# Loading the first attention unit and the constants during the projections, and making lambda inside the attention's program

**Trace summary.** How to read it: one execution, slowest core, us unless ns; L and a number is a source line. 1 busy time by engine, 2 the same in 40 slices (tenths; PEclk the granted TensorE clock), 3 DMA queues, 4 the chain that set the end, 5 groups by cost and what they waited for, 6 DMA issues and landing times. The chain is left out here.

```text
span 3425.6 us, 57118 instructions
## 1 busy us (share of the span) xinstructions
PE 3079.3 (90%) x20083; PEld 2587.5 (76%) x20083; DVE 2648.1 (77%) x6155; ACT 1193.3 (35%) x2244; POOL 1260.7 (37%) x1184
## 2 busy tenths in 40 slices
PE   6999589898388987675899999999999999999998
PEld 5788345555266665675799998989999999989897
DVE  6545356453079997996798988989898989889898
ACT  5544244554133331796222221313222222313131
POOL 0000123233000000001465656565566656565654
PEclk9999899999699997898899999999999999999999
DMA  4312689997688846278999999999999999999997
GB/s 154 122 66 77 211 315 373 347 351 269 234 301 305 294 154 215 81 215 286 351 350 340 349 347 357 340 362 342 342 353 336 359 348 346 347 347 345 350 349 263
DMA packets 397648, 992.98 MB, mean 290 GB/s; under 512 B 36914, under 2 KB 163763, under 8 KB 394099
## 3 DMA queue, kind: packets, MB, share of 16 engines
q0 software_dynamic: 147040, 595.54, 47.7%
q1 hardware_dynamic: 248034, 383.50, 32.3%
q10 hardware_dynamic: 2368, 11.54, 0.9%
HBM read 911.53 MB, written 146.41 MB: 309 GB/s over the span
## 5 line engine op out<-in xcount | busy, mean ns | idle before, releaser
L1990 PE MATMUL banks<-x_hi,u_hi 128*128 128x320 f32 x2048 | 635.1, 310 | 39.6 <-ACT gelu L2122 30.4
L1990 PE MATMUL banks<-x_lo,u_hi 128*128 128x320 f32 x2048 | 634.8, 310 | 0.0
L1990 PE MATMUL banks<-x_hi,u_lo 128*128 128x320 f32 x2048 | 634.8, 310 | 0.0
L1951 POOL DMA_INDIRECT uv_row<-in_v_rows,expert_tok x384 | 492.3, 1282 | 355.2 <-DVE y_tok_space L2182 245.4
L1951 POOL DMA_INDIRECT uv_row<-in_u_rows,expert_tok x384 | 499.9, 1302 | 319.4 <-DVE dots L2156 219.5
L2182 DVE SCALAR_TENSOR_TENSOR y_tok_space<-uv_row,share,y_tok_space 128x1024 f32<-128x1024 f32 x415 | 533.1, 1285 | 2.5 <-DMA uv_row<-in_v_rows,expert_tok 0.3
L2156 DVE CUSTOM_DVE_ANT_0 uv_row<-uv_row,x_tok 128x1024 f32<-128x1024 f32 x416 | 507.8, 1224 | 0.8 <-issue 0.7
L2007 PE MATMUL banks<-v_hi,coef_hi 128*128 128x512 f32 x1280 | 499.2, 390 | 5.1 <-issue 5.1
L2007 PE MATMUL banks<-v_lo,coef_hi 128*128 128x512 f32 x1280 | 499.0, 390 | 0.0
L2007 PE MATMUL banks<-v_hi,coef_lo 128*128 128x512 f32 x1280 | 498.6, 390 | 0.0
L1990 PEld LDWEIGHTS banks<-x_hi,u_hi 128*128 128x128 f32 x2048 | 386.3, 189 | 41.2 <-issue 30.6
(11 more groups left out here) (255 smaller groups left out, 5191.9 us busy)
## 6 DMA issues: line engine op xcount, KB each, us to landing
keys_ps<-in_cache_k SPq DMA_DIRECT2D x256, 256.0 KB, 7.1
values_ps<-in_cache_v POOLq DMA_DIRECT2D x256, 256.0 KB, 6.2
uv_raw<-in_u SPq DMA_DIRECT2D x128, 512.0 KB, 6.8
uv_raw<-in_v SPq DMA_DIRECT2D x128, 512.0 KB, 6.8
scratch_gates<-stage SPq DMA_DIRECT2D x10, 4096.0 KB, 30.5
gates<-scratch_gates SPq DMA_DIRECT2D x128, 320.0 KB, 6.1
out_win_k_out<-in_state_k POOLq DMA_DIRECT2D x8, 4088.0 KB, 14.3
out_win_v_out<-in_state_v POOLq DMA_DIRECT2D x8, 4088.0 KB, 26.5
```

What stands on the lines that cost most here:

```text
L1951: pool.indirect_dma_start(out=rows[n % ROWS][:, :], out_offset=None, in_=io["u_rows" if kind == "u" else "v_rows"], in_offset=bass.Indirec ...
L1990: ins = nc.tensor.matmul(bank[:, c, 0:CH], u[r][a][:, k * P:(k + 1) * P], x2[b][:, k, c * CH:(c + 1) * CH], start=(k == 0 and a == b), sto ...
```

**Starting point.**

- time, median of three (lowest to highest): 3426.48 us (3424.6 to 3427.77)
- the profiled execution's own time: 3427.22 us
- its span: 3425.6 us
- PE busy: 3079.3 us (90%)
- DVE busy: 2648.1 us (77%)
- ACT busy: 1193.3 us (35%)
- POOL busy: 1260.7 us (37%)
- last matmul of the projections starts: 360.53 us
- first matmul of the attention starts: 383.93 us
- PE busy, 372 to 400 us: 12.07 of 28 us
- granted TensorE clock, 372 to 400 us: 0.56 of full speed

**Reference program.**

```python
lam = (jnp.exp(jnp.sum(lambda_q1[l] * lambda_k1[l]))
       - jnp.exp(jnp.sum(lambda_q2[l] * lambda_k2[l])) + lam_init)
qa, ka, va, qb, kb, vb = project(hp, norm1_g[l], w_in[l], qnorm_a[l], knorm_a[l], qnorm_b[l], knorm_b[l])
oa = diff_attn_prompt(qa, ka, va, lam)
ob = dilated_prompt(qb, kb, vb)
...
oa = diff_attn_sample(qa, ka, va, cache_a_k[l], cache_a_v[l], page_table, lam)

def diff_weights(s, lam):
    p = jax.nn.softmax(s, axis=-1)
    return p[:, 0] - lam * p[:, 1]
```

**Change tried.** Ten tiles (the buffers of unit 0, the samples' new queries and keys, two constants, the page table, lambda's vectors) and four semaphores now live across both programs. At the start of the fifth segment of the projections SyncE issues their loads; those that read what the projections made wait for its stores. Lambda's program is gone: VectorE and ScalarE make the column in the attention's program, and on VectorE the first two tiles' biased scores now stand ahead of the setup of the samples' query blocks.

```diff
+AHEAD_AT = 4
-def project(nc, io, sems, ident, bank):
+def project(nc, io, sems, ident, bank, ahead):
...
+                if c == AHEAD_AT:
+                    load_inputs_ahead(sp, io, *ahead)
+                    for slot in range(3):
+                        sp.wait_ge(h_stored[slot], stores(V, V[0] + 1, 0, slot))
+                        sp.wait_ge(qkT_stored[slot], stores(QK, V[0] + 1, 0, slot))
+                    load_made_ahead(sp, io, *ahead)
                 tiles(sp, c, store, lambda half: load_w(c + 2) if half and c + 2 < NSEG else None)
...
-def lambda_column(nc, io, sems, out):
...
+def load_inputs_ahead(sp, io, space, loaded):
+
+    sp.dma_start(space["pages"][:, :], io["page_table"]).then_inc(loaded["pages"], 16)
+    sp.dma_start(space["lams"][:, :, :, :].rearrange("p a b d -> p (a b) d"),
+                 io["lams"].partition_broadcast(P)).then_inc(loaded["lams"], 16)
+    sp.dma_start(space["second"][:, :], io["second_map"]).then_inc(loaded["consts"], 16)
+    sp.dma_start(space["sel"][:, :, :], io["sel_a"]).then_inc(loaded["consts"], 16)
+    sp.dma_start(space["strip"][:, 0, :], io["strips"][0, :, :]).then_inc(loaded["unit"], 16)
+
+
+def load_made_ahead(sp, io, space, loaded):
+
+    sp.dma_start(space["q"][:, :], io["qkT"][0, :, 0:SEQ]).then_inc(loaded["unit"], 16)
+    sp.dma_start(space["k"][:, :], io["qkT"][4, :, 0:SEQ]).then_inc(loaded["unit"], 16)
+    sp.dma_start(space["v"][:, :, :], io["va"][0:SEQ, 0:P].rearrange("(j p) e -> p j e", p=P)).then_inc(loaded["unit"], 16)
+    sp.dma_start(space["qs"][:, :, :], io["qkT"][0:4, :, SEQ:NT].rearrange("h p t -> p h t")).then_inc(loaded["consts"], 16)
+    sp.dma_start(space["kn"][:, :, :], io["qkT"][4:8, :, SEQ:NT].rearrange("h p t -> p h t")).then_inc(loaded["consts"], 16)
...
-            sp.dma_start(pages[:, :], io["page_table"]).then_inc(pages_loaded, 16)
-            load_unit(0)
-            sp.dma_start(qs[:, :, :], io["qkT"][0:4, :, SEQ:NT].rearrange("h p t -> p h t")).then_inc(consts_loaded, 16)
-            sp.dma_start(kn[:, :, :], io["qkT"][4:8, :, SEQ:NT].rearrange("h p t -> p h t")).then_inc(consts_loaded, 16)
-            sp.dma_start(second[:, :], io["second_map"]).then_inc(consts_loaded, 16)
-            sp.dma_start(sel[:, :, :], io["sel_a"]).then_inc(consts_loaded, 16)
             sp.wait_ge(pages_loaded, 16)
...
+            dve.wait_ge(lams_loaded, 16)
+            nc.vector.tensor_tensor(prod[:, :, :], lams[:, :, 0, :], lams[:, :, 1, :], ALU.mult).then_inc(lam_step, 1)
+            dve.wait_ge(lam_step, 1)
+            nc.vector.tensor_reduce(dots[:, :], prod[:, :, :], AX_X, ALU.add).then_inc(dots_ready, 1)
+            for n in range(2):
+                bias_scores(n, 0)
+                bias_scores(n, 1)
+            dve.wait_ge(lam_exps_ready, 1)
+            nc.vector.tensor_tensor(diff[:, :], lam_exps[:, 1:2], lam_exps[:, 0:1], ALU.subtract).then_inc(lam_step, 1)
+            dve.wait_ge(lam_step, 2)
+            nc.vector.tensor_scalar(neg_lam, diff[:, :], -LAM_INIT, None, ALU.add).then_inc(lam_step, 1)
             nc.vector.memset(q_all[:, :, :, :], 0.0).then_inc(setup, 1)
             dve.wait_ge(consts_loaded, 64)
             dve.wait_ge(setup, 1)
+            dve.wait_ge(lam_step, 3)
...
             dve.wait_ge(setup, 11)
-            for n in range(2):
-                bias_scores(n, 0)
-                bias_scores(n, 1)
             combine(0)
...
             act.dma_start(bias[:, :], io["bias_a"]).then_inc(bias_loaded, 16)
+            act.wait_ge(dots_ready, 1)
+            nc.scalar.activation(lam_exps[:, :], dots[:, :], ACT.Exp).then_inc(lam_exps_ready, 1)
...
         phase(load_constants, ident)
-        phase(project, ident, bank)
-        phase(lambda_column, neg_lam)
-        phase(attend_both, ident, bank, neg_lam)
+        with ExitStack() as held:
+            ahead = first_unit(held, nc)
+            phase(project, ident, bank, ahead)
+            phase(attend_both, ident, bank, neg_lam, ahead, signals=list(ahead[1].values()))
```

More of the change, by code:

```diff
@@ new lines, in first_unit, with sb, sem @@
+def first_unit(ctx, nc):
+    def sb(name, shape, dt=F32):
+        return ctx.enter_context(nc.sbuf_tensor(f"{name}_ps", shape, dt))
+    def sem(name):
+        return nc.alloc_semaphore(name=f"{name}_ps")
+    space = {"q": sb("q0", [P, SEQ]), "k": sb("k0", [P, SEQ]), "v": sb("v0", [P, SEQ // P, P]),
+             "strip": sb("strip0", [P, 2, SEQ]), "qs": sb("q_new", [P, 4, NS]), "kn": sb("k_new", [P, 4, NS]),
+             "second": sb("second_map", [P, 1]), "sel": sb("sel", [P, 4, DQ]), "pages": sb("pages", [1, DB * PAGES], I32),
+             "lams": sb("lams", [P, 2, 2, HD])}
+    loaded = {"unit": sem("unit_loaded0"), "consts": sem("consts_loaded"), "pages": sem("pages_loaded"), "lams": sem("lams_loaded")}
+    return space, loaded
@@ L452, with attend_both @@
 PR = P // 4
 C_A = PAGES // 4
-def attend_both(nc, io, sems, ident, bank, neg_lam):
+def attend_both(nc, io, sems, ident, bank, neg_lam, ahead):
     with ExitStack() as ctx:
@@ L491, in attend_both @@
             rden_steps.append(rden_steps[-1] + (3 if is_a(n) else 1))
[L493 to L496, removed]
+        first, first_loaded = ahead
+        q = [first["q"], sb("q1", [P, SEQ])]
+        k = [first["k"], sb("k1", [P, SEQ])]
+        v = [first["v"], sb("v1", [P, QT, P])]
+        strip = [first["strip"], sb("strip1", [P, 2, SEQ])]
+        lams, prod = first["lams"], sb("lam_prod", [P, 2, HD])
+        dots, lam_exps, diff = sb("lam_dots", [P, 2]), sb("lam_exps", [P, 2]), sb("lam_diff", [P, 1])
         e = sb("exps", [P, 3, 2, SEQ])
@@ L512, in attend_both @@
         v_new = sb("v_new", [DQ, SEG])
-        qs = sb("q_new", [P, 4, NS])
-        kn = sb("k_new", [P, 4, NS])
+        qs, kn = first["qs"], first["kn"]
         q_all = sb("q_blocks_all", [P, DB, 4, PR])
         kd = sb("k_new_batch", [P, 2, 4, DQ])
-        pages = sb("pages", [1, DB * PAGES], I32)
+        pages = first["pages"]
         mins = sb("mins", [P, C_A + 1])
@@ L522, in attend_both @@
         rvec = sb("past_scale", [P, 1])
-        second = sb("second_map", [P, 1])
+        second = first["second"]
         coef = sb("coef", [P, 1])
-        sel = sb("sel", [P, 4, DQ])
+        sel = first["sel"]
         o_rows = sb("past_o_rows", [P, P])
         os_ = sb("past_o", [DQ, SEG])
-        loaded = [sem(f"unit_loaded{u}") for u in range(2)]
+        loaded = [first_loaded["unit"], sem("unit_loaded1")]
+        lams_loaded, lam_step = first_loaded["lams"], sem("lam_step")
+        dots_ready, lam_exps_ready = sem("lam_dots_ready"), sem("lam_exps_ready")
         s_in_psum = sem("s_in_psum")
@@ L539, in attend_both @@
         o_stored = [sem(f"o_stored{r}") for r in range(OUT)]
-        pages_loaded = sem("pages_loaded")
-        consts_loaded = sem("consts_loaded")
+        pages_loaded, consts_loaded = first_loaded["pages"], first_loaded["consts"]
         bias_loaded = sem("bias_loaded")
@@ L2264, in build, with phase @@
         neg_lam = ctx.enter_context(nc.sbuf_tensor("neg_lambda", [P, 1], F32))[:, :]
-        def phase(run, *args):
-            own = []
+        def phase(run, *args, signals=()):
+            own = list(signals)
             def sems(name):
```

**Effect.** Change in run time: -0.56%.

| | before | changed |
|---|---|---|
| time, median (lowest to highest) | 3426.48 us (3422.32 to 3427.77, 5 runs) | 3406.81 us (3404.93 to 3408.39, 5 runs) |
| span of the profiled execution | 3425.6 us | 3405.1 us |

The ratio is 0.9944, 95% interval 0.9933 to 0.9956: 19.7 us less, some 4 us more than the 15.5 us forecast.

The account below looks back on a forecast made before the run. The prediction took the kernel around the change to be bound by a chain of handovers, not by work. Its sum was 3426.5 - 18.9 (earlier scores) + 3.4 (setup) = 3411.0 us, range 3404 to 3419.

Parts of the forecast that it names:

- The attention starts about where lambda's program did: Gap after the projections: first scores move from 383.93 to about 365 us, 18.9 us off in the sum.
- The held issuing queue costs the projections nothing, likeliest: In the projections: loads hold the issuing queue some 12 us once, costing 0 to 3 us, likeliest none.
- No new wait at the first past scores: Behind the first scores: cache keys start as much earlier, 6 MB taking about 16 us, so no new wait was expected.
- The way to slower: Projections' stores stall by the queue's whole 12 us, attention gives nothing back: 3438 us; chance of slower 0.02.
- The setup on the path costs 3.4 us: Between first biased scores and first combine: query blocks' setup, with small operations and lambda's end, adds 3.4 us.
- The shift reaches the end, as nothing later is fixed in time: From attention to kernel end: stages are split by barriers, keys and values start earlier too, so the shift carries through.

**Why the prediction came out right, and where it was off.**

**The main cause.** The kernel became 19.7 us faster because a serial chain between the end of the projections and the attention's first scores was taken out: lambda's own program (a load, five small operations, an end and a start) and then the loads of the first unit. TensorE idled 23.0 us there before and 3.9 us after; the first scores moved from 383.93 to 364.85 us, by 19.1 us. The two parts were measured apart. With lambda's program put back alone the kernel took 3414.07 us, with the loads put back alone 3418.98 us; against the 3406.81 us of the changed kernel that is 7.3 and 12.2 us, together 19.5. At the first scores the two parts held 5.1 and 14.3 us; the differences to the totals arise in the chunks behind, by the wait and the low clock told below.

**"The attention starts about where lambda's program did."** Right: forecast about 365 us, 18.9 us in the sum; measured 364.85 and 19.1 us.

**"The held issuing queue costs the projections nothing, likeliest."** Right, though the queue was held for less than the 12 us forecast: the loads took 7.4 us of it in a stretch that had been idle, the store behind them started 0.5 us later than before, and the projections' last matmul started at 360.56 instead of 360.53 us.

**"No new wait at the first past scores"** (past scores are TensorE's scores of the samples' queries against one chunk of cached keys). Right: in the changed kernel they waited for no load. The way to slower, a stall of the projections by 12 us with nothing given back (3438.5 us by its sum, written as 3438), did not come.

**"The setup on the path costs 3.4 us."** About right as far as the first past scores (2.9 us), not shown as a term of the total. The distance shrank from 19.1 to 16.2 us there, and by their end to 15.3, where those matmuls ran at the lower clock level. With the setup put ahead of the biased scores the first past scores started only 0.8 us earlier, as the setup was not hidden there. That kernel was 3.6 us ahead at the fifth chunk of keys, 1.6 of them by a step that did not run slow, and had lost it all by the seventh, because it waited 3.64 us for the keys of the sixth. It took 3406.88 us, no less, but its four runs leave some 6 us to either side. So in that trace the keys' arrival, and not how early VectorE gets through this start, set the pace.

**"The shift reaches the end, as nothing later is fixed in time."** This is the step that failed, and it is why 15.5 us were forecast and 19.7 measured. The kernel before held a wait of 5.17 us for its sixth chunk of keys at 430.5 us, which stood in its trace and which the prediction did not price; it asked only whether a new wait would come. That chunk's load was issued behind 2 MB of unit 1 and beside four chunks of values, with the DMA engines full (share 1.06). Behind the wait TensorE's granted clock was 0.71 for 8 us, and the step took 8.0 us in place of 5.8. In the changed kernel the wait is 1.31 us and the clock stays at 1.00. From the fifth to the seventh past scores the kernel before took 17.35 us and the changed one 11.26, so 6.1 us were won there.

Part of that was only won back. The chunk arrived 17.4 us earlier while TensorE came to it only 13.5 us earlier, because the changed kernel had run its first and fourth past scores at the lower clock level, and the wait shrank by this lost ground too. From the first past scores (16.2 us apart) to the seventh (19.6) the net gain is 3.4 us. So the small miss of the forecast is what is left of a gain and a loss, and it named neither.

The test: with unit 1's loads issued one chunk earlier both kernels lose the wait, and both take 9.87 us from the fifth to the seventh past scores. The kernel before then took 3418.72 us (6.8 less than without the move), the changed one 3402.48 (4.3 less). The change was worth 16.2 us by these medians, 14.5 us against the kernel before of each series and 13 us by the ratios, near the sum's 15.5. So some 3 to 6 of the 19.7 us are a wait of the kernel before that the change made smaller by the way. That the wait is the cause is seen in the traces; its share of the total is uncertain by as much as it is large, as the intervals of the ratios are 3 to 5 us wide to either side.

The Trainium skill, "TensorE: Matmul & The Clock Gate", section "HAM oscillation — how this bites in real kernels", says that a wait for a transfer between bursts of matmuls lets the array's clock fall to half rate, so that the next burst starts slow. The traces agree: the sixth chunk's past scores took 1.93 us behind waits of 5.17, 3.50 and 3.64 us, 1.40 behind one of 2.17 us, and 1.06 or 1.07 behind 1.31 us or none. Such a wait is not the only way to the lower clock here: the changed kernel's first past scores took 1.94 us without a wait for keys.

**What stays open.** Why the chunk arrived 28 us after the end of the first past scores in the kernel before and 26 to 27 in the four others that kept the order of these loads, was not tested. Nor was why one kernel runs its first or fourth past scores at the lower clock and another does not, or the 1 us that the distance grew between 445 and 836 us.

**What to carry to other kernels.**

A gap between two programs is a chain: read from its rows who released the first work, take out the links one at a time, and each gives about its length (here 5.1 us gave 7.3, and 14.3 gave 12.2). But a transfer-bound wait just behind the gap turns a shift into something else: look for it first, since it can swallow a lead (in one trace 3.6 us became nothing) or hand back more than was shifted, and add the slow clock behind it to its price. A load issued one place earlier, into a stretch where the DMA engines idle, was worth 6.8 us in the kernel before, of 3425 us, and 4.3 us in the changed one, for one moved line.

**What the hardware showed that I had not expected.**

The short gap did not keep the clock up: the granted clock was 1.00 until 361 us, 0.80 from 361 to 365 and 0.50 from 365 on. Windows view of the changed kernel, the stretch behind its 3.9 us gap:

```profile
372.00:384.00 12.00, 8.21 (x29) 5.73 (x30) 8.70 (x34) 4.35 (x12) 0.00 (x0) 0.50 0.95 344
```

The granted clock was 0.50, 1.2 GHz, through all of it though TensorE counts as busy for 8.21 of 12 us, and the first past scores at 384.84 still took 1.94 us. In the kernel before they took 1.06 us after a gap of 23 us. Which group of matmuls meets the low clock differs between kernels that are otherwise alike, and moved single steps by 1 to 3 us.

The same load of small pieces can hold the queue for quite different times. The sample queries' load held SyncE's queue for 5.31 us at the start of the attention in the kernel before, for 5.21 us at the same place with lambda's program gone, and for 2.12 us in the projections. Unit 0's loads were issued just ahead of it each time. The DMA engines were busier in the first case (share 0.96 from 373 to 378 us, against 0.74 from 268.8 to 271 us in the projections); whether that is the reason was not tested.
